# Attention steps of a two-layer backbone: the transposes of a step move ahead of the modulation row, the head products behind it

### What does this kernel compute?

```python
mod_l = silu_c @ w_mod[l] + b_mod[l]          # 1024 x 6144 per layer, for c; the same for c_ctx

def context_attention(q, k, v, scale, sink=None):          # queries of the context: 256 keys
    s = jnp.einsum('bqhgd,bkhd->bhgqk', q, k).astype(jnp.float32) * scale
    ...
    p = jax.nn.softmax(s, axis=-1)
    o = jnp.einsum('bhgqk,bkhd->bqhgd', p.astype(v.dtype), v)

def dense_block_attention(q, k, v, scale):                 # queries of the latents: 512 keys
    ...
        s = jnp.einsum('bqhgd,bkhd->bhgqk', qblk, k).astype(jnp.float32) * scale
        p = jax.nn.softmax(s, axis=-1).astype(v.dtype)
        return jnp.einsum('bhgqk,bkhd->bqhgd', p, v)
```

### Which lines change?

Inside the loop over steps, the joint helper `heads_and_turns` is taken apart. The transposes of a step are issued right behind its scores, ahead of the wait for the modulation and of the modulation row; the head products stay behind the row and ahead of mod_turn. In steps without a row the order of head and turn is swapped. The programs of ACT, DVE and SP are not touched, nor is any wait. The order on PE becomes scores, turn, mod_row, head, mod_turn.

```diff
-                def heads_and_turns(n):
+                def heads_of(n):
                     if 3 <= n < len(pairs) + 3:
                         head(n - 3)
+
+                def turns_of(n):
                     if 2 <= n < len(pairs) + 2:
                         turn(n - 2)
 
                 for n in range(steps_of(l)):
                     if n < len(pairs):
                         scores(n)
+                    turns_of(n)
                     for i, m in enumerate(mods_at(l, n)):
                         if m:
                             pe.wait_ge(*done("mod", *mods[m - 1]))
                         mod_row(*mods[m], 7)
                         if i == 0:
-                            heads_and_turns(n)
+                            heads_of(n)
                         mod_turn(*mods[m], m % 2, 7)
                     if not mods_at(l, n):
-                        heads_and_turns(n)
+                        heads_of(n)
```

### Where does the old version spend its time?

The page is one execution under the profiler, slowest core; times in us unless marked ns, Lnnn a source line. Parts: engine busy times, 40 slices in busy tenths (PEclk is TensorE's granted clock), DMA queues, the critical chain, the costliest instruction groups (busy, mean ns, idle before and its releaser), DMA issues. The chain is left out here.

```text
span 2658.1 us, 46590 instructions
## 1 busy us (share of the span) xinstructions
PE 2578.3 (97%) x18358; PEld 2049.3 (77%) x18358; DVE 1747.4 (66%) x2600; ACT 1377.1 (52%) x2029; POOL 0.2 (0%) x4
## 2 busy tenths in 40 slices
PE   8999999999999999999999999999999999999997
PEld 6787777888788888877877898678888866666665
DVE  4866575444422233357765667977659899898897
ACT  6534375223422222255344645765557787777775
POOL 0000000000000000000000000000000000000000
PEclk9999999999999999999999999999999999999998
DMA  7010273224222223210113455985568999999996
GB/s 292 2 51 33 85 266 142 95 96 167 80 95 96 96 99 135 99 64 1 51 40 123 165 183 190 357 354 206 205 246 344 363 408 422 417 422 416 416 422 280
DMA packets 74104, 533.21 MB, mean 201 GB/s; under 512 B 8128, under 2 KB 9536, under 8 KB 9536
## 3 DMA queue, kind: packets, MB, share of 16 engines
q1 hardware_dynamic: 73632, 528.84, 51.3%
q10 hardware_dynamic: 288, 1.74, 0.2%
HBM read 529.50 MB, written 1.05 MB: 200 GB/s over the span
## 5 line engine op out<-in xcount | busy, mean ns | idle before, releaser
L1713 ACT ACTIVATE arena<-bank 128x512 f32<-128x512 f32 (+6 forms) x564 | 267.0, 489 | 726.1 <-PE bank L610 652.8
L1713 ACT ACTIVATE weights_high<-ring 128x1024 fp32r<-128x1024 f32 (+1 forms) x332 | 442.9, 1342 | 269.1 <-PE bank L610 259.5
L2517 DVE TENSOR_TENSOR weights_low<-ring,weights_high 128x1024 fp32r<-128x1024 f32 x220 | 266.7, 1224 | 398.7 <-ACT weights_high L1713 398.7
L610 PE MATMUL bank<-h_low,weights_high 128*128 128x512 f32 (+1 forms) x960 | 346.4, 361 | 0.0
L2914 DVE TENSOR_TENSOR weights_low<-ring,weights_high 128x2048 fp32r<-128x2048 f32 x112 | 255.4, 2285 | 55.3 <-ACT weights_high L1713 54.8
L610 PE MATMUL bank<-arena 64*64 64x64 f32 (+5 forms) x4944 | 266.9, 242 | 15.9 <-DVE arena L2732 4.5
L610 PEld LDWEIGHTS bank<-arena 64*64 64x64 f32 (+3 forms) x4944 | 224.4, 143 | 39.5 <-issue 14.4
L610 PEld LDWEIGHTS bank<-h_low,weights_high 128*128 128x128 f32 x960 | 181.3, 189 | 27.3
L2914 DVE TENSOR_TENSOR more_weights_low<-arena,weights_high 128x2048 fp32r<-128x2048 f32 x78 | 178.3, 2286 | 29.1 <-ACT weights_high L1713 28.1
L610 PE MATMUL bank<-h_high_gates,weights_high 128*128 128x512 f32 (+1 forms) x512 | 173.1, 338 | 4.3 <-DVE weights_low L2517 3.6
L610 PE MATMUL bank<-h_high_ffn,weights_high 128*128 128x512 f32 x448 | 175.0, 391 | 1.6 <-DVE h_low L2524 1.6
(11 more groups left out here) (384 smaller groups left out, 5123.1 us busy)
## 6 DMA issues: line engine op xcount, KB each, us to landing
ring<-wstream SPq DMA_DIRECT2D x345, 1024.0 KB, 5.3
arena<-wstream SPq DMA_DIRECT2D x153, 1024.0 KB, 8.3
xT<-xin SPq DMA_DIRECT2D x2, 1024.0 KB, 6.2
cn<-consts SPq DMA_DIRECT2D x1, 1576.0 KB, 20.7
sm<-small SPq DMA_DIRECT2D x1, 1568.0 KB, 24.2
sm<-small ACTq DMA_DIRECT2D x1, 1568.0 KB, 11.0
out<-hT SPq DMA_DIRECT2D x2, 512.0 KB, 3.0
cn<-consts ACTq DMA_DIRECT2D x1, 130.0 KB, 3.0
```

The source lines that it names most:

```text
L610: return nc.tensor.matmul(o, lhsT, rhs, start=first, stop=last)
L1713: return nc.scalar.activation(o, i, func, **kw)
L2517: step(vx.tensor_tensor(ring_low[:, u % RING, cols], ring[:, u % RING, cols], wh[:, j % 4, :].bitcast(F32), ALU.subtract), "weights low", j)
```

### How long did it take before?

| | |
|---|---|
| median of 3 runs | 2664.6 us (2663.76 to 2667.23) |
| the profiled execution's own time | 2659.94 us |
| its span, first to last instruction | 2658.1 us |
| PE busy | 2578.3 us, 97% of the span |
| PEld busy | 2049.3 us, 77% |
| DVE busy | 1747.4 us, 66% |
| ACT busy | 1377.1 us, 52% |
| POOL busy | 0.2 us |

### Faster or slower?

New time over old: 1.0016, so close to no change.

The changed kernel takes 2667.33 us (median of 22 runs, 2664.95 to 2671.82). The kernel before, run beside it, takes 2663.65 us (22 runs, 2658.74 to 2667.23). The ratio is 1.0016, with a 95% interval of 1.001 to 1.0022: slower by 4.3 us (2.7 to 5.9; the two medians lie 3.7 apart), which is clear of noise but under the 0.2% of the prediction's classes. The forecast of 2667.1 us is 0.2 us off, and that closeness is partly luck, since two errors hide in it: the three runs it started from lie 0.95 us above the longer series, and the difference was forecast as +2.5 us instead of +4.3 (+3.7 between the medians).

What follows compares the result with a forecast made beforehand. PE, 97% busy, was taken as the bound, with six rows held by a chain through ACT; -2.5 + 0.4 + 3.0 + 1.0 + 0.1 + 0.5 = +2.5 us on 2664.6 gave 2667.1 us, range 2661.6 to 2671.0.

Steps and rivals of the forecast that it cites:

- The waits gone: Layer one, steps 4 to 7 and 20 to 23: rows stop waiting for ACT's bias, 6 x 0.36 and 2 x 0.16, -2.5 us.
- the shortened chain: Waiting steps: row, head, ACT's start, copies turned, bias to next row; 4.17 us becomes 3.67, under PE's own 3.81.
- The wait for the second bank: Layer one, steps 6 and 22: the turn waits about 0.2 us for ACT to empty its second bank, +0.4 us.
- Changes of shape: PE, 64-row steps: one added border between groups of different tile shape, 15 x 0.20 = +3.0 us (0 to 5).
- free borders: Rival: PE lets groups of different shape run into each other, the 3.0 us unpaid; -0.3 us, 2664.3 us, chance 0.22.
- 96-row and mask steps: 16 steps with 96-row scores or the mask: one border goes, one is added; taken as 0 (-0.1 to +0.33 each).
- Step 2: Step 2 of each layer, no head product yet: mod_turn waits for ACT's row copy, 0.5 us each, +1.0 us (0.8 to 1.3).
- The ends: Stage ends before the first gate product: last copies turned come later, +0.1 us in layer one, +0.5 us in layer two.
- Slower by dearer borders: Rival: turn to row costs 0.20 to 0.33 us in all 31 steps, +5.7 to +9.7 us, 2670.3 to 2674.3; chance 0.15.

Runs made afterwards that it cites:

- The added product: Kernel before plus one unread product between row and head in each step with a row from n = 3: 2673.48 us (four columns), 2676.93 us (128 columns).
- The two-buffer kernel: Changed kernel with two alternating pairs of tiles for ACT's copies turned, which then wait for the head of pair n - 2: 2664.89 us, ratio 1.0006.

### Why the prediction came out as it did

- **The waits gone, -2.5 us: right.** Rows no longer wait for the bias. That PE becomes the bound, and not the shortened chain, is shown twice: 4.00 us per step in the changed kernel is the forecast 4.17 - 0.36 + 0.20, and the chain's 3.67 us turned up as 3.66 where PE had less to do. The copies start 0.18 us behind the head; 0.2 was taken.
- **The wait for the second bank, +0.4: right.** Two pairs of tiles removed 0.22 us in each of the two steps.
- **Changes of shape, 15 x 0.20: right, price and place.** 64-row steps went from 3.37 to 3.56 and from 4.25 to 4.44, 0.19 to 0.20 us each. The added product shows the price apart: 0.19 to 0.20 us behind 128 columns, 0.09 behind four. The rival of free borders falls. The Trainium skill, in "TensorEngine Tiling (Array Packing)", Key Properties, says that a change of tiling mode drains TensorE. The rows agree with it in direction.
- **96-row and mask steps, taken at 0: a term mis-sized.** The reasoning was that one border goes where another is added. It does, and the accounts nearly close: the 0.33 us behind the scores goes, but the turn's loads under the scores are stretched by 0.16 (1.02 for 0.86) and 0.17 follows the turn; the 0.17 between head and turn stands between head and mod_turn now. What is lost is mainly the 0.03 by which the turn's loads ran into mod_turn's (0.83 for a length of 0.86). Twelve 96-row steps cost about 0.04 us each, 0.52 together, and the mask step n = 3 another 0.04 in each layer: inside the bounds given (-0.1 to +0.33) but not at the value taken. This is most of the missing 0.7 us.
- **Step 2, +1.0: nearly right.** It grew by 0.57 us in each layer (0.46 of it idle on PE ahead of mod_turn), where 0.5 was taken; the sum of 1.14 lies inside the 0.8 to 1.3 given. With the mask step that is +0.62 and +0.62 in the table.
- **The ends, +0.1 and +0.5: right.** Measured +0.09 and +0.49, by the steps of the forecast: in layer one the copies start 421.02 - 419.25 = 1.77 us behind the row (1.8 forecast) and the gate's first product 425.15 - 421.02 = 4.13 us behind them, as before. In layer two the way from these copies to the gate is 5.28 us, where it was 5.29; they come later behind the scores. The two-buffer kernel shows that the copies' wait for the head, which the working took into account, sets both ends.
- **Sum: 2.5 forecast, 3.21 in the stages, 4.3 (2.7 to 5.9) in the time.** The stages' figure lies in the interval. The other 1.1 us was not found and may be none: outside the two stages the code is the same, but the time from one stage to the next was 1018.97 to 1022.02 us over the thirteen profiles, and from the second gate to the end 1159.20 to 1165.56, in an order that doesn't follow the changes.
- **Slower by dearer borders** needed about 0.19 us in every one of 31 steps; the 96-row steps at 0.04 refute it.

### What carries over to other kernels?

On PE, price a new order of groups by the changes of tile shape that it adds and removes, and by the last product of the group that is left; here a border of 0.20 us, paid fifteen times, outweighed six waits of 0.36 and two of 0.16. Before moving work on the bound engine to break a chain, see whether a short link on an engine with room can be moved instead: on ACT, the bias ahead of the copies took the same waits out at the price of a 0.08 us wait. Where the effect is below what the whole time can tell, compare stage lengths between fixed instructions, which repeated to 0.02 us here.

### What did the runs show of the hardware?

- The price of a change of tile shape on PE depends on the columns of the product that is left: with an added product of 4 columns 0.09 us, of 128 columns 0.19 to 0.20 us; behind 256-column 64-row scores the loads pause for 0.33 us. In the kernel before the loads of 64-row scores begin 0.32 us behind those of mod_turn, whose products have 4 columns, and after the change those of 96-row scores 0.21 us behind them (1466.74 - 1466.53): the same 0.1 us.
- Between groups that keep the 128*128 shape there is no pause: the loads of the added product and of mod_turn start 0.23 us apart, though the first take 0.30. Such a product with its load costs 0.22 us at 4 columns as at 128. Scores of 96 rows behave towards the whole-array transposes like the same shape: the transposes' loads begin 0.03 us behind the scores' loads and are stretched from 0.86 to 1.02 us, where 64-row scores leave a pause of 0.33.
- With the same pause ahead of it (1.97 to 2.00 us) the first stretch of layer one's gate had a granted clock from 0.50 to 1.00 in nine kernels, one execution of each; the pause alone doesn't set it.
